# The triangular inverse of a delta rule: blocked forward substitution on VectorE in place of doubling levels on TensorE

**Trace summary.** The page is one execution under the profiler, slowest core; times in us unless marked ns, Lnnn a source line. Parts: engine busy times, 40 slices in busy tenths (PEclk is TensorE's granted clock), DMA queues, the critical chain, the costliest instruction groups (busy, mean ns, idle before and its releaser), DMA issues.

```text
span 1559.8 us, 17329 instructions
## 1 busy us (share of the span) xinstructions
PE 1454.0 (93%) x7440; PEld 837.9 (54%) x7440; DVE 429.7 (28%) x815; ACT 214.9 (14%) x422; POOL 91.6 (6%) x84
## 2 busy tenths in 40 slices
PE   8999999999979998999999989989989989989986
PEld 6887899988767887444334323323323323323322
DVE  3554323214242222221222212212212212212213
ACT  3124122121133112000000000000000000000001
POOL 1112111100340000000000000000000000000000
PEclk9999999999999999999999999999999999999999
DMA  7343221225411681899999999999999999999994
GB/s 250 118 151 108 82 82 55 82 91 160 155 65 54 214 353 70 355 429 429 429 428 429 428 429 430 429 429 429 429 428 428 429 428 429 429 430 429 429 428 203
DMA packets 92030, 471.03 MB, mean 302 GB/s; under 512 B 8203, under 2 KB 63844, under 8 KB 67380
## 3 DMA queue, kind: packets, MB, share of 16 engines
q1 hardware_dynamic: 88644, 468.48, 73.7%
q0 software_dynamic: 656, 1.27, 0.3%
q10 hardware_dynamic: 2656, 0.19, 0.1%
HBM read 468.85 MB, written 1.05 MB: 301 GB/s over the span
## 4 chain that ended last, share of the span: by engine, by line
PE 60%; DMA 33%; DVE 4%; ACT 2%; issue 1%; DVEq 0%; ACTq 0%; SPq 0%
PE psum L466 58%; DMA early<-in_w_gate_up 19%; DMA ring<-in_w_gate_up 7%; DMA early<-in_w_down 5%; PE psum L470 2%; DVE early L1277 1%; DMA spare<-in_w_in 1%; ACT big L1009 1%; DVE small L1518 1%; DMA early<-in_mem 0%; DVE early L1283 0%; ACT early L1009 0%; DVE early L1280 0%; DVE small L1280 0%; ACT stat L1009 0%
## 5 line engine op out<-in xcount | busy, mean ns | idle before, releaser
L466 PE MATMUL psum<-early,big 128*64 128x512 f32 (+1 forms) x2096 | 467.3, 590 | 40.1 <-DMA early<-in_w_down 19.8
L466 PEld LDWEIGHTS psum<-early,big 128*64 128x64 f32 (+1 forms) x2096 | 146.0, 138 | 324.3 <-issue 242.7
L466 PE MATMUL psum<-spare,ring 128*128 128x256 f32 x1088 | 259.8, 388 | 6.2 <-ACT early L1009 5.2
L466 PEld LDWEIGHTS psum<-spare,ring 128*128 128x128 f32 x1088 | 203.1, 194 | 35.1 <-ACT early L1009 5.6
L466 PE MATMUL psum<-ring,big 128*64 128x512 f32 (+1 forms) x864 | 194.7, 548 | 13.4 <-DMA ring<-in_w_gate_up 8.0
L1280 DVE TENSOR_SCALAR big<-psum 128x512 f32<-128x512 f32 x64 | 41.2, 686 | 478.4 <-PE psum L466 478.4
L1009 ACT ACTIVATE big<-psum 128x512 f32<-128x512 f32 x108 | 62.6, 596 | 766.4 <-PE psum L466 397.2
L1277 DVE TENSOR_TENSOR X<-X,psum 128x1024 f32<-128x1024 f32 (+1 forms) x72 | 80.8, 1159 | 235.7 <-PE psum L466 235.7
L466 PEld LDWEIGHTS psum<-ring,big 128*64 128x64 f32 (+1 forms) x864 | 81.9, 148 | 110.6 <-issue 78.3
L466 PE MATMUL psum<-big 128*128 128x128 f32 (+1 forms) x768 | 128.1, 395 | 1.4 <-ACT big L1009 1.4
L466 PE MATMUL psum<-early 128*128 128x128 f32 (+3 forms) x830 | 113.5, 284 | 0.7 <-ACT early L1009 0.6
(11 more groups left out here) (152 smaller groups left out, 728.6 us busy)
## 6 DMA issues: line engine op xcount, KB each, us to landing
early<-in_w_gate_up SPq DMA_DIRECT2D x86, 2048.0 KB, 38.7
early<-in_w_down SPq DMA_DIRECT2D x43, 2048.0 KB, 40.2
ring<-in_w_gate_up SPq DMA_DIRECT2D x32, 2048.0 KB, 39.1
ring<-in_w_in SPq DMA_DIRECT2D x34, 1024.0 KB, 5.1
spare<-in_w_down SPq DMA_DIRECT2D x11, 2048.0 KB, 39.4
ring<-in_w_down SPq DMA_DIRECT2D x10, 2048.0 KB, 40.2
spare<-in_w_gate_up SPq DMA_DIRECT2D x10, 2048.0 KB, 37.5
ring<-in_xattn_w_kv SPq DMA_DIRECT2D x4, 1024.0 KB, 5.0
```

The lines of the kernel that those rows point to most:

```text
L466: return pe.matmul(out, lhsT, rhs, start=start, stop=stop)
```

**Timings so far.**

| what | value |
|---|---|
| median of three runs | 1561.73 us (1560.5 to 1561.78) |
| the profiled execution, its time and its span | 1561.57 us, 1559.8 us |
| TensorE busy in the span | 1454.0 us (93%) |
| VectorE, ScalarE, GpSimd busy in the span | 429.7, 214.9, 91.6 us |
| 200 to 350 us (delta rule): TensorE, VectorE, ScalarE, GpSimd busy | 148.88, 37.60, 30.01, 22.79 us |
| the same stretch: share of the DMA engines, data rate | 0.25, 79 GB/s |
| from about 660 us to nearly the end (experts): data rate | mostly 428 to 430 GB/s |
| granted TensorE clock, mean | 0.993 |

**Reference program.**

```python
kb = k * beta[..., None]
vb = v * beta[..., None]
decay = jnp.where(incl, jnp.exp(jnp.where(incl, diff, 0.0)), 0.0)
a_mat = jnp.where(strict, jnp.einsum('bhnid,bhnjd->bhnij', kb, k) * decay, 0.0)
t_mat = lax.linalg.triangular_solve(a_mat + eye, jnp.broadcast_to(eye, a_mat.shape),
                                    left_side=True, lower=True, unit_diagonal=True)
u = t_mat @ vb
w = t_mat @ (kb * jnp.exp(g)[..., None])
...
def step(state, xs):
    v_new = u_n - jnp.einsum('bhck,bhkv->bhcv', w_n, state)
    o = jnp.einsum('bhck,bhkv->bhcv', qd_n, state) + jnp.einsum('bhij,bhjv->bhiv', qk_n, v_new)
    state = state * gl_n[..., None, None] + jnp.einsum('bhck,bhcv->bhkv', kd_n, v_new)
```

**Patch.** The six levels are gone. The diagonal 32x32 blocks of all 16 matrices (four blocks each) are now inverted together on VectorE: 31 steps of forward substitution, each with one multiply, one shuffle that spreads a row over 32 partitions, and one subtraction. VectorE then transposes the blocks. Two joining levels on TensorE (32 to 64, then 64 to 128) complete the inverse with 112 products of 32x32 and 64x64 blocks. The score products of all four pairs (`pre`) come first, and 102 fillers stand beside the substitution. Scaling of k and v moves from VectorE to ScalarE (`take_kv`); GpSimd clears and fills `Um` and `T64` and computes `qd` once. The uses of the inverse (`after`) follow, pair by pair, with five fillers between the parts. The constant level masks are not loaded any more.

```diff
+    pre_goal = [table_goal[-1] + 4, table_goal[-1] + 8, table_goal[-1] + 110]
+    block_goal = [pre_goal[-1] + 6 * (i + 1) for i in range(4)]
+    part_goal = [[block_goal[-1] + 25 * b + 5 * (i + 1) for i in range(5)] for b in range(HEADS // 2)]
...
+            def pre(b):
+                if b >= 2:
+                    pe.wait_ge(s["kk_ok"], b - 1)
+                for h in range(2):
+                    for t in range(TT):
+                        m, k, q = 2 * h + t, HEADS + 2 * b + h, 2 * b + h
+                        mm(PB[4 + b % 2][:, tile(m)], cT[:, k, tile(t)], cT[:, k, tile(t)])
+                        last = mm(PB[6 + b % 2][:, tile(m)], cT[:, k, tile(t)], cT[:, q, tile(t)])
+                last.then_inc(s["pre_mm"], 1)
...
-                for lv in range(1, LEVELS):
-                    pe.wait_ge(s["lt_ok"], 6 * b + lv)
-                    if lv > 1:
-                        pe.wait_ge(s["tu_ok"], 6 * b + lv - 1)
-                    for m in range(4):
-                        last = mm(PB[2][:, m * P:(m + 1) * P], LT[:, m, :], Tm[:, m, :])
...
-                        for m in range(4):
-                            mm(PB[3][:, m * P:(m + 1) * P], Um[B][:, m, :], M1s[:, m, :])
-                    for m in range(4):
-                        last = mm(PB[4][:, m * P:(m + 1) * P], M1s[:, m, :], Um[B][:, m, :])
...
+            fill(pre_goal[2])
+
+            pe.wait_ge(s["tc_ok"], 1)
+            pe.wait_ge(s["kv_ok"], 2)
+            for m in range(NM):
+                for e, o in ((0, 1), (2, 3)):
+                    last = mm(PB[2][blk_rows(o), m * BL:(m + 1) * BL], AT[blk_rows(e), m, blk_rows(o)], Tc[blk_rows(e), m, :])
+            last.then_inc(s["m1_mm"], 1)
+            fill(block_goal[0])
+            pe.wait_ge(s["m1_ok"], 1)
+            for m in range(NM):
+                cs = slice(m * BL, (m + 1) * BL)
+                mm(PB[3][blk_rows(1), cs], Uc[blk_rows(1), m, :], M5[blk_rows(1), m, :])
+                for e, o in ((0, 1), (2, 3)):
+                    last = mm(PB[3][blk_rows(e), cs], M5[blk_rows(o), m, :], Uc[blk_rows(o), m, :])
+            last.then_inc(s["c_mm"], 1)
+            fill(block_goal[1])
...
+            for m in range(NM):
+                last = mm(PB[4 + m // 8][64:P, m % 8 * 64:(m % 8 + 1) * 64], AT[0:64, m, 64:P], T64[0:64, m, :])
...
+            for m in range(NM):
+                last = mm(PB[6 + m // 8][0:64, m % 8 * 64:(m % 8 + 1) * 64], M6[64:P, m, :], Um[64:P, m, 64:P])
...
+                for part in range(5):
+                    after(b, part)
+                    if part == 1 and b < 2:
+                        turn_kv(b + 2)
+                    fill(part_goal[b][part])
...
+            dve.wait_ge(s["dc_ok"], 1)
+            dve.stream_shuffle(rowB[0][:, :, 0:BL - 1], Dc[:, :, 1:BL], [0] * BL)
+            dr()
+            for j in range(BL - 1):
+                n = BL - 1 - j
+                tt(prod[:, :, 0:n], rowB[j % 2][:, :, 0:n], Uc[:, :, j:j + 1].to_broadcast([P, NM, n]), ALU.mult)
+                if n > 1:
+                    dve.stream_shuffle(rowB[(j + 1) % 2][:, :, 0:n - 1], Dc[:, :, j + 2:BL], [j + 1] * BL)
+                dr()
+                tt(Uc[:, :, j + 1:BL], Uc[:, :, j + 1:BL], prod[:, :, 0:n], ALU.subtract)
+                dr()
+            dve.transpose(flat2(Tc), flat2(Uc)).then_inc(s["tc_ok"], 1)
```

More of the change, by code:

```diff
@@ L37 @@
 WARM_FIRST, WARM_STEP = 12, (4, 4)
-LEVELS = 7
+BL = 32
 SCALE = DH ** -0.5
@@ L76, in constants @@
     c[:, K_IOTA:K_IOTA + P] = i % CAP
[L77 to L80, removed]
+    lv = np.zeros((1, 1), np.float32)
     for t in range(TT):
@@ L219, in build @@
         small = sb("small", [P, 96])
-        levels = mb[:, :, :].rearrange("p a b -> p (a b)")[:, 0:LEVELS * P]
         zeros = mb[:, KT - 1, :]
@@ L250, in build @@
         at["early"] = CT_END
-        QKm, AT, kd, vb, Um = ([E(4, P) for _ in range(2)] for _ in range(5))
-        qd = [E(2, P) for _ in range(2)]
-        LT, M1s, Tm, dd, u, sqo, lno = (E(4, P) for _ in range(7))
+        NM = HEADS * TT
+        QKm, AT = E(NM, P), E(NM, P)
+        kd, vb = ([E(4, P) for _ in range(2)] for _ in range(2))
+        qd = E(HEADS, P)
+        at_temps = at["early"]
+        Dc, Uc, prod = (E(NM, BL) for _ in range(3))
+        at["early"] = at_temps
+        u, sqo, lno = (E(4, P) for _ in range(3))
         wT, S1, vn = E(2, P), E(2, P), E(2, P)
         assert at["early"] <= OA
-        sq, lnr, ddh = QKm, AT, [kd[0][:, 2 * i:2 * i + 2, :] for i in range(2)]
+        at["early"] = 0
+        T64, M6 = E(NM, 2 * BL), E(NM, 2 * BL)
+        Um = E(NM, P)
+        assert at["early"] <= STAGE
+        rowB = [mb[:, 2 * i:2 * i + 2, :].rearrange("p a b -> p (a b)").rearrange("p (m n) -> p m n", n=BL) for i in range(2)]
+        Tc, M5 = (mb[:, 2 * i:2 * i + 2, :].rearrange("p a b -> p (a b)").rearrange("p (m n) -> p m n", n=BL) for i in (2, 3))
+        sq, lnr = ([v[:, 4 * i:4 * i + 4, :] for i in range(2)] for v in (QKm, AT))
+        ddh = [kd[0][:, 2 * i:2 * i + 2, :] for i in range(2)]
         at["early"] = OA - HEADS * 2 * SEQ - 16
@@ L300, in build @@
         proj_done proj_taken conv_ok sig_ok mul_ok
-        lv_in sq_ok ss_mm rinv_g qk_ok bc_mm dd_ok ed_ok tab_ok pre_mm qkm_ok kd_ok vt_mm vb_ok u0_ok qd_ok t0_mm t0_ok lt_ok m1_mm m1_ok c_mm tu_ok
+        sq_ok ss_mm rinv_g qk_ok bc_mm dd_ok ed_ok tab_ok pre_mm kk_ok kv_mm kv_ok qd_ok dc_ok tc_ok um0_ok um5_ok t64_ok m1_mm m1_ok c_mm um_ok
         u_mm u_ok w_ok s_mm s_ok ws_mm vn_ok o_mm sqo_ok so_mm lno_ok oa_ok
@@ L429, in _ @@
                 if n == RING:
-                    sp.dma_start(levels, a["levels"]).then_inc(s["lv_in"], 16)
                     sp.dma_start(R[:, :], a["rope"]).then_inc(s["rope_in"], 16)
@@ L581, in _, with tile, turn_kv @@
                 fill(table_goal[i])
[L586 to L606, removed]
+            def tile(m):
+                return slice(m * P, (m + 1) * P)
+            def pre(b):
[7 more added lines that the diff above has]
+                last.then_inc(s["pre_mm"], 1)
+            def turn_kv(b):
+                if b:
+                    pe.wait_ge(s["kv_ok"], b)
+                for h in range(2):
+                    for t in range(TT):
+                        m = 2 * h + t
+                        tr(PB[2][:, tile(m)], cT[:, HEADS + 2 * b + h, tile(t)])
+                        last = tr(PB[3][:, tile(m)], cT[:, 2 * HEADS + 2 * b + h, tile(t)])
+                last.then_inc(s["kv_mm"], 1)
             def after(b, part):
@@ L610, in after @@
                 if part == 0:
-                    pe.wait_ge(s["tu_ok"], 6 * b + 6)
-                    if b < 3:
-                        pe.wait_ge(s["qkm_ok"], b + 2)
+                    pe.wait_ge(s["kv_ok"], b + 1)
+                    if b == 0:
+                        pe.wait_ge(s["um_ok"], 1)
+                    else:
+                        pe.wait_ge(s["oa_ok"], b)
                     for m in range(4):
-                        mm(PB[5][:, m * P:(m + 1) * P], Um[B][:, m, :], vb[B][:, m, :])
+                        mm(PB[5][:, tile(m)], Um[:, 4 * b + m, :], vb[B][:, m, :])
                     for h in range(2):
-                        last = mm(PB[6][:, h * P:(h + 1) * P], kd[B][:, 2 * h + 1, :], Um[B][:, 2 * h + 1, :])
+                        last = mm(PB[6][:, tile(h)], kd[B][:, 2 * h + 1, :], Um[:, 4 * b + 2 * h + 1, :])
                     last.then_inc(s["u_mm"], 1)
@@ L620, in after @@
                     pe.wait_ge(s["u_ok"], b + 1)
-                    if b < 3:
-                        pe.wait_ge(s["vb_ok"], b + 2)
                     for h in range(2):
-                        last = mm(PB[7][:, h * P:(h + 1) * P], kd[B][:, 2 * h, :], u[:, 2 * h, :])
+                        last = mm(PB[7][:, tile(h)], kd[B][:, 2 * h, :], u[:, 2 * h, :])
                     last.then_inc(s["s_mm"], 1)
@@ L629, in after @@
                     for h in range(2):
-                        last = mm(PB[6][:, h * P:(h + 1) * P], wT[:, h, :], S1[:, h, :])
+                        last = mm(PB[6][:, tile(h)], wT[:, h, :], S1[:, h, :])
                     last.then_inc(s["ws_mm"], 1)
@@ L635, in after @@
                         o = PB[5][:, h * SEQ:(h + 1) * SEQ]
-                        mm(o[:, 0:P], u[:, 2 * h, :], QKm[B][:, 2 * h, :])
-                        mm(o[:, P:SEQ], S1[:, h, :], qd[B][:, h, :], True, False)
-                        last = mm(o[:, P:SEQ], vn[:, h, :], QKm[B][:, 2 * h + 1, :], False, True)
+                        mm(o[:, 0:P], u[:, 2 * h, :], QKm[:, 4 * b + 2 * h, :])
+                        mm(o[:, P:SEQ], S1[:, h, :], qd[:, 2 * b + h, :], True, False)
+                        last = mm(o[:, P:SEQ], vn[:, h, :], QKm[:, 4 * b + 2 * h + 1, :], False, True)
                     last.then_inc(s["o_mm"], 1)
@@ L642, in after @@
                     mm(PB[7], ones, flat2(sqo)).then_inc(s["so_mm"], 1)
[L644 to L654, removed]
```

(173 more changed lines are left out.)

**Forecast.** TensorE was taken to bound the delta-rule stage and so the kernel. Removed 64.7 us, less 17 for small products, 4 waiting for VectorE's chain and 2 for shorter cover: 42 us less, 1520 us, range 1509 to 1535.

**Outcome.** New time over old: 0.9666, so faster.

The changed kernel takes 1510.20 us (median of four runs, 1506.53 to 1511.85) against 1561.76 us before (four runs, 1560.50 to 1563.21). The ratio is 0.9666 with a 95% interval of 0.9646 to 0.9686: 51.6 us less, inside the stated range of 1509 to 1535 and 10 us under the stated time of 1520.

The account below looks back on a forecast made before the run.

Parts of the forecast that it names:

- The stage is bound by TensorE and what it saves reaches the end: Delta-rule stage: TensorE sets the time, 45.2 us a pair of heads; all later work starts behind it, so savings carry through.
- Removed: 272 products, 16 transposes and a hole of 0.56 us in each of the four pairs, 64.7 us: TensorE, per pair: 68 products at 0.22 us, four transposes (0.49 us) and the hole make 16.2 us, four times 64.7.
- Added on TensorE: 112 small products at 0.15 us, 17 us: Joining products on TensorE: estimated 0.15 us each because their weights are small too, 17 us in all, at most 28.
- Added on VectorE: a chain of 45 us that ends 4 us late: Serial substitution on VectorE: 39 + 5 us, 1 for the transpose, beside 44 us of fillers; TensorE waits some 4 us.
- Shorter cover between the parts of each pair: 2 us: Delta-rule stage, between the parts of each pair: less filler work there costs perhaps 2 us more.
- The strongest way to be slower: short rows cost VectorE 0.87 us an operation: VectorE chain: 92 operations take 80 us, TensorE idles some 43; with 0.25 us small products, about 1568 us; slower: chance 0.04.

**Why the prediction was right, and where its sum was off.**

The main cause of the gain is that TensorE has less to issue. The delta-rule stage is bound by TensorE, and the change takes 272 products of 128x128 (0.22 us each) and 16 transposes out of it, and puts 112 small products, 7.0 us in all, in their place; the serial work that replaces the rest runs on VectorE beside projection products that TensorE had to do anyway. Three runs show it. With 80 of the old products left out of the kernel before, and its chain of hops from engine to engine kept but for one subtraction a level, the stage got 19.7 us shorter, of which 17.8 us are 80 x 0.2225 us. With 272 products put back into the changed kernel, and read by nothing, the kernel took 1563.95 us, against 1560.38 us before; so with the products back no gain is left, though the chain of hops and the loading of the masks stay away. With only 51 of the 102 projection products beside VectorE's chain, TensorE stood idle for 24.46 us and the kernel took 1529.67 us, against 1510.20 us with all 102.

Point by point, as the prediction had them:

- *The stage is bound by TensorE and what it saves reaches the end.* Right: the stage went from 202.08 to 150.29 us, 51.79 us less, and the spans differ by 50.6 us.
- *Removed: 272 products, 16 transposes and a hole of 0.56 us in each of the four pairs, 64.7 us.* Right to within 0.6 us: the products cost 0.2225 to 0.2234 us each in both directions, but the hole stands ahead of three pairs, not of the first.
- *Added on TensorE: 112 small products at 0.15 us, 17 us.* This is the term that was mis-sized: 1.84 + 1.13 + 2.01 + 2.01 = 7.0 us, 10 us less, as much as the difference between 1520 and 1510 us (the misses of the other terms, below, about cancel). The price started from products with 15 columns and full 128x128 weights (0.25 us) and went down by an estimate for the smaller weights, which was not low enough: alone in their place 32x32 blocks take 0.066 us and 64x64 blocks 0.126 us. And the 32x32 products lie in three places of the array in turn and overlap: 48 of them took 1.13 us, and 3.15 us when all were put into one place.
- *Added on VectorE: a chain of 45 us that ends 4 us late.* Near: it ran 44.3 us (168.31 to 212.58; 31 shuffles, where 30 were counted) and TensorE waited 2.51 us. Not foreseen: in the profiled execution TensorE's granted clock was at its lower level behind the hole (0.51 and 0.52), and the six fillers there took 5.26 us in place of 2.79, 2.5 us more. Together 5.0 us against the 4 stated. With eight more fillers beside the chain both were gone, and the kernel gained 57.8 us over before in place of 51.6.
- *Shorter cover between the parts of each pair: 2 us.* Three gaps of 0.29 us, 0.9 us (five fillers last 2.45 us there to the next start, 2.16 us elsewhere).
- *The strongest way to be slower: short rows cost VectorE 0.87 us an operation.* It did not happen: the multiplies of 240 elements took 0.41 us, half of the 0.87 us of the operation of that size before, which reads its elements with a stride. The time of about 1568 us given for this way is also some 3 us low by its own terms: 80 us of operations, 5 of pauses and 1 for the transpose, begun 2.5 us late, pass the 44 us of cover by 44.5 us, not 43, and the 2 us of shorter cover are left out.

The terms as measured: 64.7 - 7.0 - 2.5 - 2.5 - 0.9 = 51.8 us, and the stage shows 51.79. So close a match is chance: the missing fourth hole is 0.6 us, and the six fillers ahead of each 64x64 level take 2.79 us where six times 0.433 us are 2.60.

That the time came out inside the stated range has luck in it too. No term was given for its low end of 1509 us, and the median lies only 1.2 us above it. The fall of the clock, which the prediction did not foresee, cost 3.2 us in the profiled execution (0.7 us in the 32 small products, 2.5 us in the fillers); with the clock full the time would be about 1507 us, an estimate from these two numbers. The fastest of the four executions, 1506.53 us, fits that: its mean granted clock was 0.992, the others' 0.989 to 0.990.

What stays open is when the clock falls. Behind a hole of 2.51 us it fell, behind a hole of 2.50 us in the run with the products put back it stayed full; with half the cover it fell inside the hole of 24.46 us; and in the run with all small products in one place it fell a second time right behind them, with no hole between. The runs show that the lower clock can follow a hole, not what decides it.

**What to carry to other kernels.**

Where one engine sets the time, a serial chain of 44 us on an idle engine is nearly free if as much independent work of the busy engine stands beside it; count that cover, and give it a little more than the chain, since here eight more products of 0.43 us gained another 6 us. Price small matmuls by the size of their weights and by where they lie, not by their columns alone: with 128x128 weights 15 columns cost 0.25 us and 128 columns 0.22 us, while 32x32 blocks cost 0.066 us in one place and 0.024 us in three places, where they overlap. Test such a reading by putting the removed work back where nothing reads it.

**What the runs showed of the hardware that was not expected.**

A GpSimd multiplication held up a VectorE operation with two operands from SBUF. In the timeline after, GpSimd now computes `qd` while VectorE masks the last table:

```profile
152.25 2.36 POOL L1768 TENSOR_TENSOR early<-early,spare 128x1024 f32<-128x1024 f32 x1 [9.70 <-ACT spare L1025]
...
152.28 2.61 DVE L1316 TENSOR_TENSOR early<-early,C 128x256 f32<-128x256 f32 x1
```

The same VectorE operation took 0.42 us in the kernel before, with no GpSimd work beside it; here it ended 0.3 us after GpSimd's. The four runs made from the changed kernel show the same (2.60 or 2.61 us each), and in each GpSimd started first, by 0.02 or 0.03 us. It cost nothing, as VectorE had to wait for TensorE soon after (0.44 us). The Trainium skill, "SBUF — State Buffer", in "SBUF: two separate sides", says that VectorE and GpSimd share one pair of ports under an exclusive lock: between a VectorE operation with two inputs from SBUF and a GpSimd operation that reads SBUF, the one that starts first has it for its whole instruction and the other is blocked. The 2.61 us agrees. Later, GpSimd's clearing of 128x1024 elements (0.95 us, from 168.34 us) ran beside VectorE's first shuffle (0.73 us) without such a sign; that one reads no SBUF on GpSimd's side and has one input on VectorE's.
